# Norms taken out of their own stages: sums beside the residual stages, scaled tiles at the head of the next one

**Profile.** The page is one execution under the profiler, slowest core; times in us unless marked ns, Lnnn a source line. Parts: engine busy times, 40 slices in busy tenths (PEclk is TensorE's granted clock), DMA queues, the critical chain, the costliest instruction groups (busy, mean ns, idle before and its releaser), DMA issues. The chain is left out here.

```text
span 3174.5 us, 28622 instructions
## 1 busy us (share of the span) xinstructions
PE 2789.5 (88%) x10078; PEld 1514.7 (48%) x10079; DVE 1057.9 (33%) x2502; ACT 604.0 (19%) x1334; POOL 137.0 (4%) x240
## 2 busy tenths in 40 slices
PE   3999788999899999978889997859996789958995
PEld 1446554444345454534555674534443347534443
DVE  1001564011255666422526322221113237331113
ACT  1220465000000000011522102111110217311110
POOL 0000000000000000000000000021111001002111
PEclk9998689999999999988899658879997889978997
DMA  8404100211125343410000002249723100037943
GB/s 205 88 31 144 52 31 1 79 76 63 73 106 211 159 195 149 197 38 27 1 1 1 1 0 119 115 165 363 297 86 113 41 0 2 1 146 261 370 156 113
DMA packets 52116, 339.45 MB, mean 107 GB/s; under 512 B 8238, under 2 KB 10976, under 8 KB 34592
## 3 DMA queue, kind: packets, MB, share of 16 engines
q1 hardware_dynamic: 31152, 273.59, 23.8%
q0 software_dynamic: 12320, 36.74, 3.3%
q10 hardware_dynamic: 8528, 27.57, 2.2%
HBM read 296.69 MB, written 40.14 MB: 106 GB/s over the span
## 5 line engine op out<-in xcount | busy, mean ns | idle before, releaser
L183 PE MATMUL banks<-H,ring 128*128 128x512 f32 (+3 forms) x1840 | 774.0, 578 | 50.1 <-PEq L403 14.2
L183 PEld LDWEIGHTS banks<-H,ring 128*128 128x128 f32 (+1 forms) x1840 | 354.0, 193 | 455.7 <-issue 448.6
L183 PE MATMUL banks<-gate_up_w,H 128*128 x800 | 354.7, 596 | 0.1
L183 PE MATMUL banks<-hidden,ring 128*128 128x512 f32 x512 | 231.1, 614 | 0.3 <-PEq L213 0.3
L183 PEld LDWEIGHTS banks<-gate_up_w,H 128*128 128x128 f32 x800 | 149.2, 192 | 169.7 <-issue 169.3
L183 PE MATMUL banks<-down_w,hid_t 128*128 x400 | 180.0, 593 | 2.0 <-DVE hid_t L2011 2.0
L183 PEld LDWEIGHTS banks<-hidden,ring 128*128 128x128 f32 x512 | 100.2, 197 | 125.0 <-issue 125.0
L2004 DVE TENSOR_TENSOR hid<-silu_a,banks 128x256 f32<-128x256 f32 x50 | 21.1, 421 | 328.3 <-ACT silu_a L2073 228.9
L183 PE MATMUL banks<-ring,H 128*128 128x128 f32 (+3 forms) x480 | 121.4, 416 | 2.6 <-PEq L329 2.6
L183 PEld LDWEIGHTS banks<-down_w,hid_t 128*128 128x128 f32 x400 | 75.8, 190 | 97.1 <-issue 97.1
L263 DVE SCALAR_TENSOR_TENSOR mlp_up_scaled<-ring,silu_c,mlp_up_scaled 128x512 f32<-128x512 f32 x168 | 118.8, 749 | 3.0
(11 more groups left out here) (378 smaller groups left out, 3273.8 us busy)
## 6 DMA issues: line engine op xcount, KB each, us to landing
ring<-in_weights SPq DMA_DIRECT2D x70, 2048.0 KB, 9.9
gate_up_w<-in_experts SPq DMA_DIRECT2D x32, 2048.0 KB, 13.6
down_w<-in_experts SPq DMA_DIRECT2D x32, 1024.0 KB, 9.2
y_rows<-H ACTq DMA_DIRECT2D x50, 512.0 KB, 8.7
h_rows<-rt_rows SPq DMA_DIRECT2D x10, 512.0 KB, 2.9
bias_tables<-table_ac SPq DMA_DIRECT2D x1, 3840.0 KB
bias_tiles<-bias_tables SPq DMA_DIRECT2D x12, 256.0 KB, 2.9
bias_tables<-table_b SPq DMA_DIRECT2D x1, 2560.0 KB
```

Source lines behind the costliest of these rows:

```text
L183: last = pe.matmul(out, lhsT, rhs, start=n == 0, stop=n == len(pairs) - 1)
```

**Timings so far.**

| what | before |
|---|---|
| median of 3 runs | 3171.69 us (3170.74 to 3178.63) |
| profiled execution, its own time | 3176.24 us |
| its span in the profile | 3174.5 us |
| TensorE (PE) busy | 2789.5 us, 88% |
| VectorE (DVE) busy | 1057.9 us, 33% |
| ScalarE (ACT) busy | 604.0 us, 19% |
| GpSimd (POOL) busy | 137.0 us, 4% |
| mean granted TensorE clock | 0.898 |

**Reference program.**

```python
def rms_norm(x, g):
    xf = x.astype(jnp.float32)
    y = xf * lax.rsqrt(jnp.mean(xf * xf, axis=-1, keepdims=True) + EPS)
    return (y * g.astype(jnp.float32)).astype(x.dtype)
...
def modulate(x, gain, shift, scale):
    return rms_norm_2(x, gain) * (1 + scale) + shift
...
# first block: project, three attention branches, then
h = rms_norm(x, norm_mix[layer])
proj = h @ w_in[layer]
...
x = x + jnp.sum(gate * y, axis=2) @ w_out[layer]
h = rms_norm(x, norm_mlp[layer])
x = x + jnp.square(jax.nn.relu(h @ w_up[layer])) @ w_down[layer]
...
# softmax_attend of the even and odd layers
s = jnp.einsum('bqhgd,bkhd->bhgqk', q, k).astype(jnp.float32) * (Dh ** -0.5)
p = jax.nn.softmax(s, axis=-1)
o = jnp.einsum('bhgqk,bkhd->bqhgd', p.astype(v.dtype), v)
```

**Change tried.** Eight things change together.

- The sum of squares is made in the stage that makes x: in each residual stage ScalarE squares a tile as soon as it is added to, GpSimd adds the squares up, TensorE sums once at the end, and ScalarE makes the roots before the stage ends (`Sums`). The sums have one or two banks of PSUM, so the products have fewer. In the combine stage of the first experts TensorE sums the squares of each token tile.
- The scaled tiles are made at the head of the next stage, a tile at a time, with the products waiting for each tile (`Scaled`); the shift goes to ScalarE.
- The inputs come in four pieces, with squares and sums behind each (`start`); the constants come through ScalarE's queue, the rest of the inputs behind the ring's first loads.
- The bias tables are made and stored beside the first projections (`Derived`), in one store.
- The router's weights are stationary and h streams by; its logits are then turned.
- The mods are summed as rows of 512 (two products a block) and go through DRAM and a transpose.
- GpSimd multiplies the second head's probabilities, outside branch A.
- In attention without bias (the even layer) the first transposes go ahead of the scores.

```diff
+class Scaled:
+    def __init__(self, core, parts, scale, shift=None):
+        self.core, self.parts, self.scale, self.shift = core, parts, scale, shift
+        self.waited = 0
+    def ready(self, pe, p):
+        made = self.core.flags["h_made"]
+        def wait(k):
+            if KD * p + k + 1 > self.waited:
+                self.waited = KD * p + k + 1
+                pe.wait_ge(made.sem, made.value(self.waited))
+        return wait
+    def vector(self, dve):
+        core, f = self.core, self.core.flags
+        for p, (t0, tn) in enumerate(self.parts):
+            root = core.roots[:, t0:t0 + tn]
+            for k in range(KD):
+                x, h = core.X[:, k, t0:t0 + tn], core.H[:, k, t0:t0 + tn]
+                if self.shift is None:
+                    dve.scalar_tensor_tensor(out=h, in0=x, scalar=self.scale(k, p), in1=root, op0=ALU.mult,
+                                             op1=ALU.mult).then_inc(f["h_made"].sem, 1)
+                else:
+                    dve.tensor_tensor(h, x, root, ALU.mult).then_inc(f["h_scaled"].sem, 1)
+    def scalar(self, act):
+        core, f = self.core, self.core.flags
+        if self.shift is None:
+            return
+        for p, (t0, tn) in enumerate(self.parts):
+            for k in range(KD):
+                h = core.H[:, k, t0:t0 + tn]
+                act.wait_ge(f["h_scaled"].sem, f["h_scaled"].value(KD * p + k + 1))
+                act.activation(h, h, ACT.Identity, bias=self.shift(k, p), scale=self.scale(k, p))\
+                    .then_inc(f["h_made"].sem, 1)
...
+    def square(self, act, m, t0, tn, ready=None):
+        f = self.core.flags
+        if ready is not None:
+            act.wait_ge(*ready)
+        if m == 0:
+            act.activation(self.sums[:, t0:t0 + tn], self.core.X[:, m, t0:t0 + tn], ACT.Square)\
+                .then_inc(f["x_squared"].sem, 1)
+            return
+        i = self.count
+        self.count += 1
+        if i >= 2:
+            act.wait_ge(f["x_added"].sem, f["x_added"].value(i - 1))
+        act.activation(self.squares[i % 2][:, 0:tn], self.core.X[:, m, t0:t0 + tn], ACT.Square)\
+            .then_inc(f["x_squared"].sem, 1)
...
+    def pool_add(self, pool, n, i, t0, tn):
+        f = self.core.flags
+        s = self.sums[:, t0:t0 + tn]
+        pool.wait_ge(f["x_squared"].sem, f["x_squared"].value(n + 1))
+        if i:
+            pool.wait_ge(f["x_added"].sem, f["x_added"].value(i))
+        pool.tensor_tensor(s, s, self.squares[i % 2][:, 0:tn], ALU.add).then_inc(f["x_added"].sem, 1)
...
+        z = len(self.fixed)
+        for n, i, final, m, t0, tn in self.entries:
+            if not final:
+                continue
+            bank = core.bank(self.first_bank + z, P, tn)
+            pe.wait_ge(f["x_added"].sem, f["x_added"].value(self.adds))
+            pe.matmul(bank, core.const("ones"), self.sums[:, t0:t0 + tn], start=True, stop=False)
+            pe.wait_ge(f["x_squared"].sem, f["x_squared"].value(n + 1))
+            pe.matmul(bank, core.const("ones"), self.squares[i % 2][:, 0:tn], start=False, stop=True)\
+                .then_inc(f["x_summed"].sem, 1)
+            z += 1
+    def scalar_roots(self, act):
+        core, f = self.core, self.core.flags
+        parts = self.fixed + self.parts
+        for z, (t0, tn) in enumerate(parts):
+            r = core.roots[:, t0:t0 + tn]
+            act.wait_ge(f["x_summed"].sem, f["x_summed"].value(z + 1))
+            act.activation(r, core.bank(self.first_bank + z, P, tn), ACT.Ln, bias=core.eps[:, 0:1], scale=1.0 / D)\
+                .then_inc(f["x_rooted"].sem, 1)
+            act.wait_ge(f["x_rooted"].sem, f["x_rooted"].value(2 * z + 1))
+            act.activation(r, r, ACT.Exp, scale=-0.5).then_inc(f["x_rooted"].sem, 1)
...
 
                     pe.wait_ge(f["mod_scaled"].sem, f["mod_scaled"].value(m + 1))
-                    for j in range(4):
-                        for v in range(2):
-                            last = pe.matmul(core.bank(7, P, 1, 8 * m + 2 * j + v),
-                                             scaled[:, m % 2, v, j * P:(j + 1) * P], core.const("ones")[:, 0:1],
-                                             start=True, stop=True)
-                    last.then_inc(f["mod_summed"].sem, 1)
+                    if m:
+                        pe.wait_ge(f["mod_copied"].sem, f["mod_copied"].value(m))
+                    products(pe, core.bank(7, 2), [(core.const("pick_row")[:, 2 * v:2 * v + 2], scaled[:, m % 2, v, :])
+                                                   for v in range(2)]).then_inc(f["mod_summed"].sem, 1)
...
-def normalise(core, name, parts, scale, shift=None):
...
-            @block.tensor
-            def _(pe):
-                for n in range(N):
-                    (t0, tn), k = parts[n // KD], n % KD
-                    pe.wait_ge(f["squared"].sem, f["squared"].value(n + 1))
-                    pe.matmul(core.bank(n // KD, P, tn), core.const("ones"), squares[:, n % 2, 0:tn],
-                              start=k == 0, stop=k == KD - 1).then_inc(f["summed"].sem, 1)
...
                 for n in range(N + 3):
+                    if not biased and 2 <= n < N + 2:
+                        transposes(n - 2, slice(0, 1))
                     if n < N:
                         scores(n)
+                    if not biased and 2 <= n < N + 2:
+                        transposes(n - 2, slice(1, None))
                     if n >= 3:
                         values(n - 3)
-                    if 2 <= n < N + 2:
+                    if biased and 2 <= n < N + 2:
                         transposes(n - 2)
 
...
                                                  op1=ALU.add).then_inc(f["weighted"].sem, 2)
                         return
-                    for z, p in enumerate((p0, p1)):
-                        dve.tensor_scalar(p, p, stats[:, n % 4, 4 + z:5 + z], u["coef"][z], ALU.mult, ALU.mult)\
-                            .then_inc(f["weighted"].sem, 1)
+                    dve.tensor_scalar(p0, p0, stats[:, n % 4, 4:5], u["coef"][0], ALU.mult, ALU.mult)\
+                        .then_inc(f["weighted"].sem, 1)
 
...
+                    if n and not pairs[n - 1]["merged"]:
+                        m, u = n - 1, pairs[n - 1]
+                        p = probs[:, m % SL, 1, 0:u["width"]]
+                        pool.wait_ge(f["inverted"].sem, f["inverted"].value(m + 1))
+                        pool.tensor_scalar(p, p, stats[:, m % 4, 5:6], u["coef"][1], ALU.mult, ALU.mult)\
+                            .then_inc(f["pool_weighted"].sem, 1)
...
+            for i in range(4):
+                sp.dma_start(core.X[:, 2 * i:2 * i + 2, 0:S], x[:, 2 * i:2 * i + 2, :])\
+                    .then_inc(f[f"x_loaded{i}"].sem, 16)
             core.feed(sp, 0)
+            sp.dma_start(onehot[:, :], dram["onehot"]).then_inc(f["late_loaded"].sem, 16)
+            sp.dma_start(rel[:, :], dram["rel"]).then_inc(f["late_loaded"].sem, 16)
+            sp.dma_start(core.X[:, :, S:T], c).then_inc(f["late_loaded"].sem, 16)
+            sp.dma_start(core.router[:, :, :, :], dram["router"]).then_inc(f["late_loaded"].sem, 16)
...
+            for i in range(4):
+                act.wait_ge(f[f"x_loaded{i}"].sem, 16)
+                act.activation(core.H[:, 2 * i:2 * i + 2, 0:S], core.X[:, 2 * i:2 * i + 2, 0:S], ACT.Square)\
+                    .then_inc(f["x_squared"].sem, 1)
+            act.wait_ge(f["made"].sem, f["made"].value(1))
+            act.wait_ge(f["x_summed"].sem, f["x_summed"].value(1))
+            core.s_chain(act, act.activation(core.roots[:, 0:S], core.bank(0), ACT.Ln, bias=core.eps[:, 0:1],
+                                             scale=1.0 / D))
+            act.activation(core.roots[:, 0:S], core.roots[:, 0:S], ACT.Exp, scale=-0.5)
...
-                for lo, table in ((0, table_ac), (12, table_b)):
-                    n = table.shape[0]
-                    sp.dma_start(dram["bias"][lo:lo + n], table[:, :].rearrange("h (o t) -> h o t", o=1)
-                                 .broadcast_to([n, P, TABLE])).then_inc(f["tables_stored"].sem, 16)
...
+    def sync(self, sp):
+        core, f = self.core, self.core.flags
+        sp.wait_ge(f["made"].sem, f["made"].value(1))
+        sp.dma_start(core.dram["bias"], self.table[:, :].rearrange("h (o t) -> h o t", o=1)
+                     .broadcast_to([20, P, TABLE])).then_inc(f["tables_stored"].sem, 16)
...
+    def tensor(self, pe):
+        core, f = self.core, self.core.flags
+        pe.wait_ge(f["late_loaded"].sem, 64)
+        pe.wait_ge(f["lam_made"].sem, f["lam_made"].value(1))
+        pe.matmul(core.bank(7, P, 2), core.const("ones"), self.prod[:, :], start=True, stop=True)\
+            .then_inc(f["lam_summed"].sem, 1)
+        pe.matmul(core.bank(5, 20), self.rel[:, :], self.onehot[:, 0:512], start=True, stop=True)
```

(114 more changed lines are left out.)

393 lines of the change are left out of this document (229 added, 164 removed).

**Effect.** New time over old: 0.9577, so faster.

| what | before | after |
|---|---|---|
| median | 3172.73 us (4 runs, 3170.74 to 3178.63) | 3040.56 us (4 runs, 3034.54 to 3042.74) |
| ratio to before | | 0.9577 (95% interval 0.9558 to 0.9597) |
| profiled execution, its own time | 3176.24 us | 3034.54 us |
| its span | 3174.5 us | 3032.8 us |
| TensorE busy | 2789.5 us | 2697.9 us |

The kernel is 132 us (4.2%) faster, where 150 us were forecast. Of the 141.7 us, 91.6 are TensorE's busy time and 50.1 its idle time. The sums of squares count as busy although they go at the pace of the squares: 68.7 us of busy time before, 28.2 after. The routers' scores fell from 34.5 to 15.7 us.

A forecast was written before the change was run, and what follows sets the result against it. TensorE was taken to bound the kernel almost everywhere, busy 2789.5 of 3174.5 us. Head, norms and routers (144 us), even attention (12) and perhaps 4 more, against about 10 lost, gave 150 us less: 3022 us, range 2985 to 3068.

The forecast's parts named there:

- The head: Start to first projection: squares follow the pieces of x, store beside the projections; start at about 20 us, some 46 less.
- 13 us ahead of the MLP: Norm before the MLP: the same estimate as for the even layer's norm takes 13 us from it.
- about 20 ahead of the odd layer: Norm before the odd layer: about 20 us less, its last sums staying in its way.
- 22 us for the even layer's norm: Norm before the even layer: 29.3 us without projections falls to about 7, so 22 less.
- The few us that the forecast allowed: At the head, the first projection's third job may wait a few us for the late inputs.
- the new sums of the mods: Modulation sums: together with the other attentions they give perhaps 4 us.
- The routers: 26 and 17 us forecast: With the router stationary, 48.1 us from last product to turning of rows becomes 22 at the first; 17 less at the second.
- Attention: 12 us forecast for the even layer: Even attention, TensorE working 97.65 of 124 us: transposes put ahead of the scores fill part of its wait, say 12 us.
- the other attentions and the mods together: Attentions other than the even layer's, and the modulation sums: perhaps 4 us won.
- The risk it named: 120 probability tiles on GpSimd: if each took 1.5 us beyond hiding, 180 us come back, about 3200 us; slower given 0.03.
- The allowance: Set against the gains: a lower clock, fewer banks and sums in the residual stages, about 10 us lost.

**Why the prediction was right in direction and size, and which of its steps missed.**

The forecast was 3022 us, 150 us less, within 2985 to 3068. The kernel takes 3040.56 us, 132 us less.

**Main cause.** Most of the gain is the time that TensorE lost around the norms. Before, each norm stood between two dense stages, and TensorE's next products waited for squares, sums, roots, eight scaled tiles and the shifts. Now squares and sums lie beside the stage that makes x, and the next products need only one scaled tile. With five of the six norms put back as stages of their own, and all else as changed, the kernel took 3126.43 us: 85.9 us of the 132 came back. Ahead of the MLP the stretch between products fell from 19.2 to 5.2 us. The head, with the sixth norm, adds 38.0 us in the trace, attention about 22, and some of all this is lost again beside the MLP.

**The norms, step by step.** The forecast took 13 us ahead of the MLP (14.0 measured), and about 20 ahead of the odd layer (21.1 from the first expert's gather to the projection); both hold. It took 22 us for the even layer's norm, with 7 left of 29.3; measured, 12.3 are left, so 17.0 are won, and with the norm put back as a stage the kernel lost 17.1 there. The five missing are a stage that loads the rotation tables between the last product and the next: SyncE issues at 1332.37 us and VectorE starts at 1338.78. Such a stage had been there before too, and the estimate had left it out.

**The head: right mechanism, one term missed.** The forecast said that the norm waited for the store of the bias tables, and that the first projection would start at 20 us in place of 67.69. It came at 29.70. The forecast knew that a stage lasts as long as SyncE's issues, and used it against the old table store, but not on the new start stage, whose last issue, the router's load, held SyncE for 19.53 us. With the late inputs (one-hot table, bias weights, context x, router) issued one stage later the first projection started at 18.45 us, and the kernel took 3029.38 us. The few us that the forecast allowed for a product that waits for the late inputs were 0.61 us in that run. The store counted for less than the forecast's reason suggests: with the tables made and stored in a stage of their own again, the first projection started at 41.65 us and the kernel took 3045.33 us, so 26 of the 38.0 us are there without that work beside the projections.

**The mods: the step that failed.** The forecast gave the new sums of the mods a small gain, as part of 4 us. They cost 26.8 us: with the eight one-column products of before put back, the kernel took 3013.77 us, and the MLP's two stages 496.4 us in place of 520.4. TensorE's busy time for the sums is the same either way: 45.4 us before (22.9 in the one stage and 22.5 in the other) and 45.0 after (twice 22.5). What is new is the way through DRAM, whose ends are both on the path. GpSimd's last store must land before the MLP's first stage can end (8.25 us idle, 0.32 with the columns), and at the end of the second the store and the load back stand ahead of the last product (12.48 us, none with the columns). Nine waits for ScalarE's copies of the rows add 6.9 us. Together TensorE idles 27.3 us more in the two stages than with the columns; 3.4 us less busy time make that the 23.9 us by which they are longer. A diff that adds a store and a load should have been priced at both ends.

The Trainium skill, "DMA: Bandwidth & Descriptors", section "Rules for kernel authors", advises to issue a transfer early and to wait for it late. By that rule the last blocks of the mods would have to come earlier or their use later; the two waits here agree with it, and no run tried such an order.

**The routers: 26 and 17 us forecast, 21.0 and 18.7 measured.** (The second: 71.8 us before, from the last product's end at 2795.05 to the first gather at 2866.86; 53.1 after, from 2672.60 to 2725.73.) At the first router the scores fell from 20.64 to 10.50 us, about as the forecast wanted, but this alone won 0.9 us there (92.41 against 93.31 us, with the norm as its own stage and the router stationary) and 4.0 at the second. Earlier logits bring the row stores into the transfer of the first expert weights, and ScalarE waits 12.83 us for one store. With the weights issued behind the rows that wait was 1.55 us, but GpSimd's scatters (the indirect stores of each slot's token) then took 10.3 us to land in place of 2.6, at the second router 9.3 in place of 2.3, and the kernel took 3040.74 us, the same as the changed kernel's 3040.56. So at the first router transfers, and not TensorE's scores, set the end of the stretch. The Trainium skill, in the same page, section "Issuing engines are not separate DMA queues", says that transfers of the sync, scalar and gpsimd engines run on the same 16 DMA engines and interleave. The scatters are GpSimd's and the weights SyncE's, and the landing of the scatters did grow from 2.6 to 10.3 us here when the weights were issued later. The page calls the time of initiating a transfer usually small beside the transfer; here one issue held SyncE for 19.53 us, and the measurement decides.

**Attention: 12 us forecast for the even layer, 15.9 measured.** The reason given, transposes that fill part of TensorE's wait, was a part of it. With both heads' probabilities on VectorE again the even attention, with the products behind it, took 162.17 us against 155.99 in the change and 171.88 before: 6.2 us are GpSimd's help, and 9.7 are left for the transposes ahead of the scores, whose order no run put back alone. Of these 9.7 only 2.7 are idle time filled; 7.1 are less busy time for the same products, at a granted clock of 0.93 in place of 0.88. The same help gave 7.0 us in the first block's branches, which the forecast had inside 4 us for the other attentions and the mods together. The risk it named, GpSimd so slow that 180 us come back, did not come: the 128 x 768 tile takes 908 ns on GpSimd and 611 on VectorE, side by side instead of one behind the other.

The Trainium skill, "GPSIMD Engine Reference", section "Elementwise — side-by-side cycle accounting", has a two-input add of 2048 float32 1.96 times slower on GpSimd than on VectorE. Here the 128 x 512 adds of squares take 1263 ns on GpSimd and VectorE's adds of the same shape about 690, 1.83 times, so the trace agrees roughly; for the multiplication above, with one tile as input, it is 1.5 times (908 against 611).

**The allowance.** The 10 us for a lower clock, fewer banks and sums beside the residual stages were for the wrong things. The mean granted clock rose from 0.898 to 0.916, and the sums beside the residual stages cost nothing that shows: the MLP's two stages took 520.4 us with them and 520.6 with the five norms as stages again. A miss of 26.8 us on one term, and 8 at the head, was covered in part by 10 us set aside for others and by GpSimd's help, which gave 7.0 us in the first block's branches. That the total came within 19 us is in part luck.

**What to carry to other kernels.**

A stage's length is the last engine's, and that may be the one that only issues: look for what SyncE does last in a stage, and for a store that must land before the stage can close. Work taken off a bottleneck by way of DRAM is free only where neither its last store nor its load back stands ahead of the next product. And when an engine's part gets shorter, ask which transfers will now meet: the first router's 10 us went into waiting for row stores behind weights.

**What the runs showed of the hardware that was not expected.**

- An issue can wait for what is ahead of it: the 6400 KB store was issued in 0.95 us in the change and with the tables in a stage of their own, but the ring's load issued right behind it in the change took 36.54 us to issue. Before, the store of 2560 KB issued behind one of 3840 KB took 26.50 us; there the first loads were still moving too (420 GB/s until 30 us), and no run separates the two. The router's load, 160 KB (128 x 320 float32), issued at 8.83 us behind ring loads and the context's x, took 19.53 us; issued at 18.61 us it took 9.96, so that both ended near 28.5 us.
- While GpSimd and VectorE weigh the two heads at the same time, VectorE's longest operation is 1186 ns against 617 when it works alone, with medians of 645 and 611: VectorE is sometimes held up. No run shows why.
- Six weight loads issued 23 us later at the first router (1968.22 in place of 1944.93 us) left the kernel's median unchanged to 0.2 us: the row stores' wait fell by 11 us, and the scatters' landing grew by 8.
